# Six TensorE operand tiles moved to 16, 32, 48, 224 or 240 bytes past a multiple of 512

### What is the reference?

```python
def conv_ffn(h, w_up, conv_w, conv_b, w_down):
    z = dwconv(h @ w_up, conv_w, conv_b, FFN_CONV // 2)
    g, v = jnp.split(z, 2, axis=-1)
    return (jax.nn.silu(g) * v) @ w_down

def chunk_mlp_mix(h, w_in, g_v, w_s, b_s, w_out):
    z = jax.nn.gelu(h @ w_in)
    u, v = jnp.split(z, 2, axis=-1)
...
    return (u * s.reshape(bsz, length, A_WIDTH)) @ w_out

def swa_layer(x, norm_g, w_in, w_out, sinks, k_sh, v_sh, cos, sin):
    q, gate = jnp.split(rms_norm(x, norm_g) @ w_in, 2, axis=-1)
...
    return x + (o * jax.nn.silu(gate)) @ w_out
```

### What does the change do?

The six tiles `xth`, `xtl`, `hth`, `htl`, `obh`, `obl` are placed 32, 224, 16, 16, 240 and 48 bytes further into their regions. `ob` follows `obh`, whose place it shares. The base of all regions falls by 512 bytes, and the regions from `O_W` on keep their addresses, so that there is room for 512 bytes more. `up_unit`'s joint view of high and low tiles gets a step that fits the new distance. No instruction is added, removed or reordered, and shapes, dtypes and waits are the same.

```diff
 KB = 1024
-BASE = 17408
+BASE = 16896
 O_RAW, O_HI, O_LO = BASE, BASE + 32 * KB, BASE + 48 * KB
 O_XT = BASE + 64 * KB
 O_V = BASE + 98 * KB
-O_W = BASE + 130 * KB
-O_ACC = BASE + 164 * KB
-O_H = BASE + 180 * KB
-O_ADA = BASE + 196 * KB
-O_S = BASE + 204 * KB
+O_W = BASE + 130 * KB + 512
+O_ACC = BASE + 164 * KB + 512
+O_H = BASE + 180 * KB + 512
+O_ADA = BASE + 196 * KB + 512
+O_S = BASE + 204 * KB + 512
+XTH, XTL, HTH, HTL, OBH, OBL = 32, 224, 16, 16, 240, 48
...
-        xt_ = place("xt_", [P, 2, KT * L], O_XT, F32R)
-        xth, xtl = (xt_[:, i, 0:KT * T].rearrange("p (k q) -> p k q", q=T) for i in range(2))
+        xt_ = place("xt_", [P, 2 * (KT * L + P)], O_XT, F32R)
+        xth, xtl = (xt_[:, o // 4:o // 4 + KT * T].rearrange("p (k q) -> p k q", q=T) for o in (XTH, 17408 + XTL))
+        x_step = (17408 + XTL - XTH) // 4
+        xt_both = xt_[:, XTH // 4:XTH // 4 + 2 * x_step].rearrange("p (i q) -> p i q", i=2)
...
-        hth = place("hth", [P, 16, T], O_V, F32R)
-        htl = place("htl", [P, 16, T], O_V + 16 * KB, F32R)
+        ht_ = place("ht_", [P, 2 * 16 * T + 8], O_V, F32R)
+        hth, htl = (ht_[:, o // 4:o // 4 + 16 * T].rearrange("p (k q) -> p k q", q=T) for o in (HTH, 16 * KB + HTL))
...
-        obh = place("obh", [P, KT, T], O_W, F32R)
-        obl = place("obl", [P, KT, T], O_W + 17408, F32R)
-        ob = place("ob", [P, KT, T], O_W)
+        obh_ = place("obh_", [P, KT * T + 64], O_W, F32R)
+        obl_ = place("obl_", [P, KT * T + 64], O_W + 17408, F32R)
+        ob_ = place("ob_", [P, KT * T + 64], O_W)
+        obh, obl, ob = (x[:, o // 4:o // 4 + KT * T].rearrange("p (k q) -> p k q", q=T)
+                        for x, o in ((obh_, OBH), (obl_, OBL), (ob_, OBH)))
...
-                    return pe.matmul(both, whi[:, r % 4, i, c * P:c * P + P], xt_[:, :, k * T:k * T + T],
+                    return pe.matmul(both, whi[:, r % 4, i, c * P:c * P + P], xt_both[:, :, k * T:k * T + T],
                                      start=first and i == 0, stop=last and i == 1, skip_group_check=True)
```

### What did one profiled run look like?

One profiled execution on the slowest core, in us unless ns is written; L12 is line 12 of the kernel. 1 busy time (PEld: TensorE's weight loads), 2 busy tenths in 40 slices (PEclk: granted clock), 3 DMA queues, 4 the chain that ended last, 5 costly groups with the idle time before them and its releaser, 6 DMA issues.

```text
span 2298.9 us, 34559 instructions
## 1 busy us (share of the span) xinstructions
PE 2263.2 (98%) x13313; PEld 1982.6 (86%) x13313; DVE 1566.7 (68%) x2108; ACT 1135.6 (49%) x1700; POOL 102.9 (4%) x202
## 2 busy tenths in 40 slices
PE   6999999999999999999999999999999999999998
PEld 5888888888888888888888889999999999878987
DVE  6988777777798865667656776666566645655755
ACT  3455444444465543555345554544544445565544
POOL 0010100111100000000000001000000000100000
PEclk9999999999999999999999999999999999999999
DMA  9999788798867756555655655444444454544453
GB/s 384 407 387 379 253 272 267 248 325 312 300 220 272 249 192 195 188 185 182 201 185 189 211 171 177 153 147 147 142 152 139 156 165 153 175 131 126 132 185 126
DMA packets 230041, 493.05 MB, mean 214 GB/s; under 512 B 9682, under 2 KB 12520, under 8 KB 226824
## 3 DMA queue, kind: packets, MB, share of 16 engines
q1 hardware_dynamic: 210384, 432.05, 54.8%
q0 software_dynamic: 14272, 50.99, 6.7%
q10 hardware_dynamic: 5256, 8.20, 1.0%
HBM read 488.49 MB, written 2.10 MB: 213 GB/s over the span
## 4 chain that ended last, share of the span: by engine, by line
PE 85%; DVE 7%; DMA 5%; issue 2%; ACT 1%; SPq 0%; POOLq 0%; DVEq 0%; ACTq 0%
PE ps L1873 30%; PE ps L1920 22%; PE ps L1934 14%; PE ps L1939 7%; PE ps L2421 4%; DMA ada<-in_ada_w 4%; DVE acc L1195 2%; DVE wlo L1127 2%; PE ps L2244 1%; DVE acc L1136 1%; PE ps L2406 1%; PE ps L2263 1%; PE ps L2052 1%; DMA raw<-in_a_w_in 1%; PE ps L2390 1%
## 5 line engine op out<-in xcount | busy, mean ns | idle before, releaser
L1127 DVE TENSOR_TENSOR wlo<-raw,whi 128x1024 fp32r<-128x1024 f32 x720 | 872.2, 1222 | 497.9 <-ACT whi L582 495.8
L582 ACT ACTIVATE whi<-raw 128x1024 fp32r<-128x1024 f32 x720 | 756.8, 1057 | 806.7 <-PE ps L1873 398.1
L1934 PE MATMUL ps<-xt__59,whi 128*128 128x512 f32 x1408 | 446.3, 396 | 1.2 <-DVE h L1345 0.7
L1873 PE MATMUL ps<-whi,xt__59 128*128 128x512 f32 x1024 | 328.2, 396 | 3.2 <-DVE xt__59 L1264 3.2
L1920 PE MATMUL ps<-xmh__60,whi 128*128 128x272 f32 x1088 | 322.7, 297 | 0.6 <-DVE h L1345 0.3
L1939 PEld LDWEIGHTS ps<-xt__59,wlo 128*128 128x128 f32 x1408 | 264.6, 188 | 59.4
L1920 PE MATMUL ps<-xmh__60,wlo 128*128 128x272 f32 x1088 | 314.9, 289 | 0.0
L1920 PE MATMUL ps<-xml__61,whi 128*128 128x272 f32 x1088 | 313.0, 288 | 0.0
L1939 PE MATMUL ps<-xt__59,wlo 128*128 128x256 f32 x1408 | 282.1, 278 | 0.0
L1873 PEld LDWEIGHTS ps<-whi,xt__59 128*128 128x128 f32 x1024 | 193.6, 189 | 43.5 <-issue 3.7
L1934 PEld LDWEIGHTS ps<-xt__59,whi 128*128 128x128 f32 x1408 | 217.1, 189 | 5.8 <-DVE h L1345 2.2
(11 more groups left out here) (338 smaller groups left out, 3254.4 us busy)
## 6 DMA issues: line engine op xcount, KB each, us to landing
raw<-in_a_w_in SPq DMA_DIRECT2D x128, 1024.0 KB, 5.2
raw<-in_ffn_w_up SPq DMA_DIRECT2D x88, 1024.0 KB, 5.0
ada<-in_ada_w POOLq DMA_DIRECT2D x96, 512.0 KB, 4.5
raw<-in_a_w_out SPq DMA_DIRECT2D x48, 1024.0 KB, 5.9
raw<-in_ffn_w_down SPq DMA_DIRECT2D x44, 1024.0 KB, 5.1
mods<-in_ada_w SPq DMA_DIRECT2D x64, 512.0 KB, 10.1
raw<-in_b_w_in SPq DMA_DIRECT2D x32, 1024.0 KB, 5.3
ada<-in_ada_w SPq DMA_DIRECT2D x16, 1024.0 KB, 8.7
```

Of the source, the lines that this page charges most:

```text
L582: act.activation(whi[:, r % 4], raw[:, r // 2, r % 2], ACT.Copy).then_inc(hi_ready, 1)
L1127: dve.tensor_tensor(wlo[:, r % 4], raw[:, r // 2, r % 2], whi[:, r % 4].bitcast(F32), ALU.subtract).then_inc(lo_ready, 1)
L1873: mm = pe.matmul(ps[:, bank + tok, :], xs[x], w[:, r % 4, i, :], start=first and i == 0 and n == 0, stop=last and i == 1 and n == 2)
L1934: return pe.matmul(both, whi[:, r % 4, i, c * P:c * P + P], xt_[:, :, k * T:k * T + T], start=first and i == 0, stop=last and i == 1, skip ...
```

### How long did it take before?

| | before |
|---|---|
| median of three runs | 2300.01 us |
| profiled execution | 2300.85 us, span 2298.9 us |
| TensorE busy | 2263.2 us (98%), 13313 matmuls |
| VectorE, ScalarE busy | 1566.7 us (68%), 1135.6 us (49%) |
| chain that ended last | 85% TensorE, 7% VectorE, 5% DMA |
| matmuls that read `xth`/`xtl` (1024 + 512 + 2 x 1408) | 4352 |
| matmuls that read `hth`/`htl` (3 x 352) | 1056 |
| matmuls that read `obh`/`obl` (3 x 112 + 3 x 16) | 384 |

### What happened to the run time?

Change in run time: +0.6%.

The change makes the kernel slower: 2314.27 us median (2311.05 to 2315.82) against 2300.05 us, a ratio of 1.006 with a 95% interval of 1.0048 to 1.0073. The profiled execution took 2315.82 us.

What follows compares the result with a forecast made beforehand. TensorE was taken to bound the kernel through matmul-to-matmul spacing; 2.5 ns regained on each of 5792 matmuls gave 14 us off 2300, hence 2286 us, range 2250 to 2306.

Steps and rivals of the forecast that it cites:

- What bounds the kernel: In stages reading the moved tiles, TensorE bounds the kernel: back-to-back matmuls with hardly any idle time before them.
- the excess over 213.3 ns: Spacing of 512-column matmuls beyond streaming time, about 13.5 ns each; perhaps partly weight load and moving stream meeting in SBUF.
- Coarse distance does not matter: 272-column tiles, stepping 64 bytes per row, run through all multiples of 64 from the weights; excess hardly smaller, 12.5 ns.
- The count: Matmuls touched by the change: 4352 + 1056 + 384 = 5792, so each nanosecond is worth 5.8 us.
- The other side: Slower case: block or row starting off a 64-byte boundary costs one more fetch, 2 ns on 5792 matmuls, 2312 us; chance 0.15.

### Why was the prediction wrong?

The main cause: starting the token tiles off multiples of 512 bytes makes each matmul dearer in the three projections in which a 128x128 block of the token tile is the stationary operand and 512 weight columns stream past. With both operands at multiples of 512 bytes such a matmul follows the last one after 226.7 ns wherever the stream runs on without waits (226.7 to 227.4 on the mean). With the token tile moved to 16, 32, 48, 224 or 240 bytes past a multiple of 512 it takes 231.1 ns (input projection), 233.0 ns (down projection) and 234.4 ns (last output projection) on the mean. Over 1536, 1056 and 384 matmuls that is 5.8 + 5.7 + 3.0 us of the 15.0 us by which the span grew. With the same new layout and all six offsets at 0 the kernel took 2299.3 us, a ratio of 0.9996 (0.9987 to 1.0006).

- **What bounds the kernel was right.** These stages are back-to-back matmuls, and a few ns on each go straight into the time. VectorE and ScalarE, which write the moved tiles, kept their busy times within 0.4 us.
- **The step that failed: that the excess over 213.3 ns was in part a clash which finer distances would relieve.** It was forecast that 2 to 3 ns of the 13.5 would come back. No offset brought any of the three projections below its mean of the kernel before. With 0 or 256 bytes they run at 226.7 to 227.4 ns, and every other placement tried was dearer by 2 to 8 ns. For these projections the kernel before was already at the lowest mean that any run showed.
- **The argument behind it was read from the wrong stage.** "Coarse distance does not matter" came from the attention projections, where weights are stationary and 272 token columns move, in rows of 1088 bytes, so that the start modulo 512 moves on by 64 bytes from row to row. In the projections of the change the token block is stationary and 512 columns move, and there coarse offsets do matter: with the down projection's tiles at 64 bytes a matmul took 233.3 ns, and with the last projection's at 128 bytes 232.4, while 256 bytes in the input projection cost nothing (227.4). The trace of the kernel before had pointed to it. A line of its chain from an attention layer's own token-stationary projection, whose blocks start at multiples of 64 bytes, gives 19.47 / 84 = 231.8 ns, against 226.8 in the down projection; no run moved these blocks, so that their placing is the reason is not shown:

```profile
1975.16 19.47 PE ps L1873 x84
```

- **The count was too large.** The sum took all 5792 matmuls that read a moved tile. The up projection's 2816, where the moved tile streams past stationary weights, went from 174.1 to 174.2 ns on the mean. Only 2976 reacted.
- **The other side was named, with a time close to the truth and for a reason that does not hold.** One more fetch for a start off a 64-byte boundary was put at 2 ns on 5792 matmuls, 2312 us. The boundary is not 64 bytes, since 64 and 128 cost as much as 16, and the price is 4 to 8 ns on half as many matmuls. It was given a chance of 0.15, and the range ended at 2306 us; that 2312 us came close to the measured 2314.27 us is luck, since a wrong price on too many matmuls gave nearly the right sum. The line above, at 231.8 ns, spoke for a loss.
- **What the price hangs on.** It is not the distance between the operands: with weights and tokens all at 16 bytes, so at equal addresses modulo 512, the three projections stayed at 231.1 to 232.7 ns. (In the up projection, with the weights stationary, it may play a part: 173.9 to 174.3 ns with the weights at multiples of 512, 176.3 with the weights alone at 16 bytes, 173.7 with weights and tokens at 16.) It is not the stationary block alone either: with the weights alone at 16 bytes every token-stationary projection took 231.6 to 231.7 ns, among them the first output projection, whose blocks the change never moved. What is shown is that one operand off is enough: the weights by 16 bytes, or the tokens by 16 to 240. Nor does an offset fix the price: with all token tiles at 16 bytes two parts of the down projection, at the same addresses, took 72.80 / 312 = 233.3 and 87.06 / 384 = 226.7 ns a matmul, and the level changed only across a wait. What happens inside stays open: with only the high tiles moved, whole stretches had all three steps dear, none dear, or the step that leads to the low tile cheapest.
- **Beside the Trainium skill.** The Trainium skill's page "TensorE: Matmul & The Clock Gate" (section "Step-by-step: what each phase is for") says that loading the next weights takes no SBUF bandwidth from the running matmul. The runs here do not show the two reads apart; they show that the mean spacing grows by 4 to 5 ns with the weights alone off by 16 bytes, and by 3 to 8 ns with the token tiles alone off by 16 to 240 bytes. The page "SBUF — State Buffer" (section "Operand start alignment") asks only for a start at a multiple of the element size and says that this is about legality, not speed; all offsets here meet it, and the spacing still differs.

### What carries over to other kernels?

When fp32r matmuls with a fresh 128x128 block each bound a stage, start both operands and all their rows at multiples of 512 bytes, which was the cheapest placing here (so did 256, in the one projection where it was tried), and look for the stages that don't: here the attention layer's token blocks at multiples of 64 bytes run some 4 ns a matmul above the others already, though no run tried them elsewhere. Judge spacing by start to start in a stage with the same stationary side and column count as the one that is to be changed; a stage with the roles turned round reacted differently here. When a layout is tuned by trial, an offset that looks good in one stage can owe it to the level on which its stretches came out behind a wait: compare unbroken stretches, and more than one execution.

### What was not expected of the hardware?

The spacing of a 512-column matmul with a token block as its stationary operand lies on few levels, and in the three projections a stretch without waits keeps its level to the end, for some 480 matmuls at most. With both operands at multiples of 512 bytes every stretch of 24 matmuls or more settled at 226.7 ns in the three projections. With the token tiles at 16 bytes it was 226.7 or 233.3, at the same addresses; with weights and tokens at 16 bytes 230.0, 231.1 or 233.3; with the weights alone at 16 bytes always 231.7. The step from 226.7 to 233.3 is 6.7 ns, 16 cycles at 2.4 GHz (226.7 ns are 544 cycles, 233.3 are 560; the granted clock was 1.00 in these stretches). The level changes only across a wait, and what puts it on one or the other there was not found. So a stage whose operands lie off can run at the low level for a whole part, as the second part of the down projection did (87.06 us for 384 matmuls), and each of these counts is from one execution. With the weights alone at 16 bytes the distances inside the last projection are 227 or 228, 230, 234 and 235 ns, in about equal numbers, with a mean of 231.7.

A wait can cost more than its own length, also with both operands at multiples of 512 bytes. In the kernel before, the distances behind the wait at 1314.0 us in the down projection are 240, 235, 233, 236, 224, 231, 236, 228, 232 and 231 ns, a mean of 232.6, before the stretch settles at 226.7. Such distances behind waits raise the means of the kernel before to 227.2 and 227.4 ns in the down and input projections.
